# Two chunks of a token tile in turn on TensorE, in the inverse stage of an RWKV-7 block

### What does this kernel compute?

```python
def step(S, inp):
    r_t, w_t, k_t, v_t, kk_t, b_t = inp
    sa = jnp.einsum('bhvk,bhk->bhv', S, kk_t)
    S = (S * w_t[:, :, None, :]
         - sa[..., :, None] * b_t[:, :, None, :]
         + v_t[..., :, None] * k_t[:, :, None, :])
    return S, jnp.einsum('bhvk,bhk->bhv', S, r_t)

S0 = jnp.zeros((Bn, H, N, N), jnp.float32)
_, ys = lax.scan(step, S0, xs)
```

### What was edited?

A new helper, `paired_units`, goes through token tiles, then heads, then the two chunks of the tile. Within `product` the loop over chunks is moved inside the loop over heads in the same way. So products next to each other in program order belong to the even and the odd chunk and use different partition halves. Number, shape, operands and outputs of the products are as before, as are the groups, marks and waits.

```diff
+def paired_units(fn):
+
+    last = None
+    for i in range(TT):
+        for h in range(NH):
+            for c in (2 * i, 2 * i + 1):
+                o, f = (c % 2) * CH, (h % 2) * CH
+                last = fn(c, i, slice(o, o + CH), h, slice(f, f + CH), h // 2)
+    return last
...
             def product(bank, a, b, g):
-                for c in range(NCH):
-                    o = slice((c % 2) * CH, (c % 2) * CH + CH)
+                for i in range(TT):
                     for p in range(4):
-                        u = unit(c, 2 * p + g)
-                        m = pe.matmul(K.PS[o, bank + g, (u % NH) * CH:(u % NH + 1) * CH], a[o, u, :], b[o, u, :],
-                                      start=u % NH == 0, stop=c >= 2 and p == 3, skip_group_check=True)
+                        for c in (2 * i, 2 * i + 1):
+                            o, u = slice((c % 2) * CH, (c % 2) * CH + CH), unit(c, 2 * p + g)
+                            m = pe.matmul(K.PS[o, bank + g, (u % NH) * CH:(u % NH + 1) * CH], a[o, u, :], b[o, u, :],
+                                          start=u % NH == 0, stop=c >= 2 and p == 3, skip_group_check=True)
                 return m
...
-            K.mark(units(lambda c, i, o, h, f, p: pe.matmul(
+            K.mark(paired_units(lambda c, i, o, h, f, p: pe.matmul(
                 K.PS[o, 6 + i, h * CH:(h + 1) * CH], MT[o, unit(c, h), :], Vt[o, i, h * CH:(h + 1) * CH],
...
-            K.mark(units(lambda c, i, o, h, f, p: pe.matmul(
+            K.mark(paired_units(lambda c, i, o, h, f, p: pe.matmul(
                 K.PS[f, 2 + c % 2, (2 * p + i) * CH:(2 * p + i + 1) * CH], Qtt[o, i, h * CH:(h + 1) * CH],
                 XT[o, unit(c, h), :], start=i + p == 0, stop=c >= 2 and p == 3, skip_group_check=True)), K.pe)
...
-            K.mark(units(lambda c, i, o, h, f, p: pe.matmul(
+            K.mark(paired_units(lambda c, i, o, h, f, p: pe.matmul(
                 K.PS[o, i, h * CH:(h + 1) * CH], XT[o, unit(c, h), :], MV[o, i, h * CH:(h + 1) * CH],
```

### Where does the old version spend its time?

One profiled execution on the slowest core, in us unless ns is written; L12 is line 12 of the kernel. 1 busy time (PEld: TensorE's weight loads), 2 busy tenths in 40 slices (PEclk: granted clock), 3 DMA queues, 4 the chain that ended last, 5 costly groups with the idle time before them and its releaser, 6 DMA issues. The chain is left out here.

```text
span 3178.0 us, 37164 instructions
## 1 busy us (share of the span) xinstructions
PE 2889.0 (91%) x16078; PEld 2004.6 (63%) x16078; DVE 729.8 (23%) x1446; ACT 410.3 (13%) x799; POOL 16.4 (1%) x36
## 2 busy tenths in 40 slices
PE   7989988888898888888899998999999999989998
PEld 3654333233576322222688887888888888788887
DVE  2231100001322100000211336431121133644112
ACT  1032201001102200000100221110010022120000
POOL 0000000000000000000000000000000000000000
PEclk9999999999999999999999999999999999999999
DMA  8312499999752699999544523034334353303340
GB/s 354 159 54 105 197 427 428 429 429 428 310 207 80 255 427 429 428 428 428 223 155 158 193 108 132 6 117 147 144 145 159 142 190 127 124 12 106 133 158 28
DMA packets 58936, 691.68 MB, mean 218 GB/s; under 512 B 10336, under 2 KB 12896, under 8 KB 14272
## 3 DMA queue, kind: packets, MB, share of 16 engines
q1 hardware_dynamic: 54544, 684.97, 53.6%
q10 hardware_dynamic: 4272, 4.95, 0.4%
HBM read 688.84 MB, written 1.05 MB: 217 GB/s over the span
## 5 line engine op out<-in xcount | busy, mean ns | idle before, releaser
L1306 PE MATMUL banks<-main,weight_ring 128*128 128x256 f32 x2560 | 559.4, 379 | 6.6 <-DVE main L1398 6.6
L953 PE MATMUL banks<-weight_ring,main 128*64 128x512 f32 (+1 forms) x1024 | 476.8, 622 | 78.9 <-DMA weight_ring<-in_up 75.6
L1306 PEld LDWEIGHTS banks<-main,weight_ring 128*128 128x128 f32 x2560 | 486.1, 190 | 74.0 <-issue 8.1
L954 PE MATMUL banks<-weight_ring,main 128*64 128x512 f32 (+1 forms) x1024 | 477.9, 623 | 0.0
L953 PEld LDWEIGHTS banks<-weight_ring,main 128*64 128x64 f32 (+1 forms) x1024 | 126.4, 128 | 382.0 <-issue 370.3
L1317 PE MATMUL banks<-main,weight_ring 128*128 128x256 f32 x1408 | 310.4, 379 | 0.0
L981 PE MATMUL banks<-weight_ring,main 128*64 128x512 f32 (+1 forms) x1024 | 241.7, 627 | 64.2 <-DMA weight_ring<-in_down 51.9
L1317 PEld LDWEIGHTS banks<-main,weight_ring 128*128 128x128 f32 x1408 | 267.5, 190 | 36.4
L1507 PE MATMUL banks<-main,weight_ring 128*128 128x256 f32 x1248 | 276.0, 381 | 0.0
L1507 PEld LDWEIGHTS banks<-main,weight_ring 128*128 128x128 f32 x1248 | 237.0, 191 | 36.2 <-issue 4.5
L981 PEld LDWEIGHTS banks<-weight_ring,main 128*64 128x64 f32 (+1 forms) x1024 | 72.1, 130 | 232.3 <-issue 232.3
(11 more groups left out here) (375 smaller groups left out, 2516.8 us busy)
## 6 DMA issues: line engine op xcount, KB each, us to landing
weight_ring<-in_gate SPq DMA_DIRECT2D x64, 2048.0 KB, 16.6
weight_ring<-in_up SPq DMA_DIRECT2D x64, 2048.0 KB, 21.1
weight_ring<-in_down SPq DMA_DIRECT2D x64, 2048.0 KB, 17.5
weight_ring<-in_f_in SPq DMA_DIRECT2D x44, 2048.0 KB, 8.2
weight_ring<-in_ada_w SPq DMA_DIRECT2D x24, 2048.0 KB, 12.9
weight_ring<-in_mix_in SPq DMA_DIRECT2D x24, 2048.0 KB, 8.1
weight_ring<-in_f_out SPq DMA_DIRECT2D x44, 1024.0 KB, 4.8
weight_ring<-in_w_in SPq DMA_DIRECT2D x6, 2048.0 KB, 24.3
```

Source lines behind the costliest of these rows:

```text
L953: pe.matmul(K.PS[0:S, hf, :], xe[:, q, k, 0:S], g[:, k, :], start=k == 0, stop=k == KC - 1, tile_position=(0, 0))
L954: m = pe.matmul(K.PS[64:64 + S, hf, :], xe[:, q, k, 0:S], u[:, k, :], start=k == 0, stop=k == KC - 1, tile_position=(0, 64))
L1306: m = pe.matmul(K.PS[:, 4 + c, g * SEQ:(g + 1) * SEQ], w[:, k, g, c * P:(c + 1) * P], H[:, k, :], start=g + k == 0, stop=g == 1 and k == K ...
```

### How long did it take before?

| | |
|---|---|
| time, median of 3 | 3179.84 us (3179.83 to 3180.16) |
| time of the profiled execution | 3179.81 us |
| span of the profiled execution | 3178.0 us |
| PE busy in the span | 2889.0 us (91%), 16078 matmuls |
| DVE / ACT busy | 729.8 us (23%) / 410.3 us (13%) |
| the products of `product` (L2048), both layers | 1920 matmuls, 76.9 us busy, mean 230 ns |
| first matmul of `product`, first layer | at 1981.20 us of the span |
| first matmul of the recurrence stage behind it (L2135) | at 2030.88 us |

### What happened to the run time?

Change in run time: -0.62%.

The kernel takes 3161.01 us (median of 4, 3158.82 to 3163.61) against 3180.00 us before: a ratio of 0.9938, 95% interval 0.992 to 0.9955. It is 19 us faster, where 30 us were forecast, and lies just above the forecast range of 3144 to 3160 us.

A forecast was written before the change was run, and what follows sets the result against it. TensorE was taken to bound the inverse stage; levels 2 to 4 (7.5 us), level 0 to level 1 (6), level 5 (1.2) and the end (1.6) give 16 us a layer, 32 in two, less 2: 3150 us, range 3144 to 3160.

The forecast's parts named there:

- the stage is bound by TensorE's small products: Inverse stage: TensorE sets the pace, idle for only 0.23 us of each 7.51 us level.
- the pace after the change: All changed loops but Q by XT were to run at about 21 ns a matmul; Q by XT keeps its pace.
- its forecast of about 5.0 us: A level was to fall from 7.5 to about 5.0 us, saving 7.5 us over levels 2 to 4.
- 160 matmuls and 1.6 us of VectorE and waits: A level's chain: 160 matmuls, 3.4 us at 21 ns instead of 5.9, plus about 1.6 us for VectorE and waits.
- The 1.2 us for level 5: Level 5 of the inverse stage was to save 1.2 us a layer, held by ScalarE's copies.
- The 1.6 us for the end of the stage: XT by MV at the end of the inverse stage was to save 1.6 us a layer.
- the 2 us taken off for instruction supply and a lower clock in new gaps: Whole kernel: 2 us subtracted from the expected saving for instruction supply and a lower clock in the new gaps.
- Level 0 at half clock: 25 ns a matmul even at half clock; level 0, MT by Vt and level 1 save about 6 us a layer.
- The way to a slower kernel that was named: Neighbours of different input halves writing one bank may not overlap: 50 ns a matmul, 24 us more, about 3200 us; slower 0.03.

### Why the prediction fell short

A matmul is here one of the two that stand in the trace for each product of the program. A quarter of TensorE's array is one input half (operand partitions 0 to 63 or 64 to 127) by one output half. The changed loops are those of `product`, which make up the levels, and three others: MT by Vt behind level 0, and Q by XT and XT by MV at the end of the stage.

**That the stage is bound by TensorE's small products held.** Taking the chunks in turn shortened a level from 7.51 to 6.27 us and the two inverse stages from 98.6 to 80.9 us, and the kernel by 19 us (ratio 0.9938, interval 0.992 to 0.9955). Nothing behind the stage took this back beyond the scatter of single executions.

**The term that was mis-sized is the pace after the change.** The prediction gave every changed loop but Q by XT 21 ns a matmul; `product` ran at 28 ns. On the 160 matmuls that a level waits for, these 7 ns are 1.1 us of the 1.3 us by which a level exceeded its forecast of about 5.0 us. The prediction had taken the 21 ns from the loop Q by XT of the kernel before, as the pace of two alternating partition halves. But that loop stays on a pair of quarters of the array for eight products only, and then moves to the other pair, whose work overlaps with the first: it uses all four quarters. The pairs of `product` use two, lower half to lower half and upper half to upper half. With Q by XT ordered so that it stays on the same two quarters for half of the loop, it ran at 26 ns; in the order of the change, which goes through all four in turn, at 15 ns.

**The main cause of the outcome: each matmul holds its quarter of the array for about 56 ns, and the new order keeps two quarters busy.** Two quarters side by side make 28 ns, which is what was measured; the old order, with runs of four products in one quarter, made 35 ns and runs of eight 49 ns, which fits work that overlaps only where the runs meet. The starts of the single records show it directly, with 58 ns, a little more than the 56 ns taken from averages. In XT by MV before the change they stand 58 to 59 ns apart within a run, and three matmuls overlap where two runs meet; `product` after the change starts two matmuls every 58 ns, and Q by XT after it four. The 56 ns are the longer of the weight load and the stream of 64 columns: with 32 moving columns alone (in `product`) or 32 weight columns alone (in XT by MV) the pace stayed at 28 ns, with both (in XT by MV) it was 16 ns. When the products of XT by Pr and Pr by XT were spread over all four quarters, with the same counts and waits, they ran at 14.5 ns, a level took 5.1 us, and the kernel 3151.63 us, close to the 3150 us that had been forecast for the change, though by another way than the forecast 21 ns.

**The sum was sound otherwise.** A level was put down as 160 matmuls and 1.6 us of VectorE and waits. With 28 ns that is 4.5 + 1.6 = 6.1 us, with the 29 ns of the single records 6.3 us; measured were 6.27 us. The 1.2 us for level 5 came out at 0.8 us. The 1.6 us for the end of the stage were met by luck: XT by MV, for which they were meant, went from 49 to 29 ns and gave 1.3 us, and Q by XT, which was to keep its pace, gave the other 0.3 us. Of the 2 us taken off for instruction supply and a lower clock in new gaps nothing shows: from level 1 to the last product the granted clock was 1.00 in both layers, and `product` stood idle only for VectorE.

**Level 0 at half clock was mis-sized for the same reason.** The forecast took 25 ns at half clock from a loop of the matrices stage that also goes over all four quarters. It was misread besides: the 60 matmuls of its 1.50 us window include those already under way at its start, and only 48 start in it, 31 ns each. Level 0 ran 64 matmuls in 3.68 us with a granted clock of 0.50, 53 ns each, about twice the 28 ns of full clock. So level 0, MT by Vt and level 1 saved 2.7 us a layer where 6 us were forecast.

**The way to a slower kernel that was named, neighbours hindering each other in one bank (50 ns a matmul, about 3200 us), did not come.** XT by MV ran at 29 ns with neighbours in one bank and at 30 ns with neighbours in two.

In the kernel before, Q by XT kept one input half for eight products and changed only the output half, and still made 20 ns a matmul, far less than the 56 ns of one quarter. The Trainium skill, "TensorE: Matmul & The Clock Gate", Part 3, says that weight loads overlap with matmuls in flight only where the row groups differ. These rows show overlap between column halves of one row half too, and a quarter that is held for the longer of load and stream, not for their sum, overlaps them even within itself. The same section says that several matmuls run at once in different tiles of the array, with which the 14.5 ns of four quarters agree.

### What carries over to other kernels?

For small products, count the quarters of the array that a loop keeps busy over a few neighbours, and divide the time that one matmul holds its quarter by that count; a pace read from another loop carries over only if that loop visits the same number. Here one quarter ran at 58 ns a matmul, two at 28 ns and four at 14.5 ns; to reach four in the levels, the output halves and banks had to be laid out for it. How long wider or narrower products hold a quarter isn't shown. Once such products stop being the limit, what follows them caps the gain: with four quarters in the 64x64 loops a level still took 5.1 us, and VectorE was busy for 3.8 us of it.

### What did the runs show that was not expected?

- Halving the moving columns or the weight columns alone does not shorten a stream of small products: 28 ns in both cases, 16 ns with both halved.
- With 32 moving columns the granted clock fell from 1.00 to 0.50 within a stretch in which TensorE's matmuls ran without a pause, in both layers of one execution and each time after a wait of 0.46 us at the start of a level. The kernel became slower than before (3189.63 us), although less was computed. Why the clock fell isn't shown.
- At 14.5 ns a matmul TensorE stood idle for 0.3 to 0.7 us in the middle of some levels with nothing in the profile that it waited for ("issue", 2.2 us in four gaps over both layers); at 28 ns no such gap stood in these loops.
- The low clock at the start of the stage lasted about 3 to 13 us, depending on the run and the layer; with the new order in `product` alone, MT by Vt took 5.61 us in the layer where it lasted longest and 3.37 us in the other of a single execution.
